# Every SBUF tile begins at a multiple of 128 bytes

**Trace summary.** One profiled execution on the slowest core, in us unless ns is written; L12 is line 12 of the kernel. 1 busy time (PEld: TensorE's weight loads), 2 busy tenths in 40 slices (PEclk: granted clock), 3 DMA queues, 4 the chain that ended last, 5 costly groups with the idle time before them and its releaser, 6 DMA issues.

```text
span 2400.0 us, 26432 instructions
## 1 busy us (share of the span) xinstructions
PE 2275.3 (95%) x10458; PEld 1838.0 (77%) x10458; DVE 1459.4 (61%) x1900; ACT 1154.4 (48%) x1667; POOL 351.9 (15%) x294
## 2 busy tenths in 40 slices
PE   8999988999999989889999999978999999989998
PEld 6887777788788777777887887547887788777886
DVE  6655655555565567555555776876555555576555
ACT  6544555444455457555444443234444444454443
POOL 0002001100100120101003952721001100211001
PEclk9999999999999999999999999989999999999999
DMA  7656433455565552335656665215655666425553
GB/s 262 196 183 208 137 122 118 157 185 184 179 213 181 166 181 84 119 120 178 189 181 196 188 184 172 82 50 184 186 185 163 189 185 187 153 88 185 184 184 122
DMA packets 111148, 396.59 MB, mean 165 GB/s; under 512 B 13232, under 2 KB 14000, under 8 KB 110896
## 3 DMA queue, kind: packets, MB, share of 16 engines
q1 hardware_dynamic: 111024, 394.90, 52.0%
HBM read 393.80 MB, written 1.05 MB: 165 GB/s over the span
## 4 chain that ended last, share of the span: by engine, by line
PE 81%; DVE 11%; POOL 4%; ACT 3%; issue 1%; DMA 1%; SPq 0%; POOLq 0%; DVEq 0%; ACTq 0%
PE bank L548 25%; PE bank L550 24%; PE bank L549 24%; POOL wlo L2559 3%; PE bank L607 2%; DVE wlo L1697 2%; PE bank L596 1%; ACT whi L1116 1%; DVE X L1850 1%; DVE X L1853 1%; PE bank L665 1%; PE bank L651 1%; PE bank L889 0%; PE bank L640 0%; DMA raw<-in_w_x_kv 0%
## 5 line engine op out<-in xcount | busy, mean ns | idle before, releaser
L1697 DVE TENSOR_TENSOR wlo<-raw,whi 128x1024 fp32r<-128x1024 f32 (+2 forms) x659 | 824.2, 1254 | 529.4 <-ACT whi L1116 522.4
L1116 ACT ACTIVATE whi<-raw 128x1024 fp32r<-128x1024 f32 (+2 forms) x718 | 754.7, 1054 | 562.6 <-PE bank L550 556.6
L548 PE MATMUL bank<-whi,XH 128*128 128x512 f32 (+2 forms) x1840 | 733.9, 399 | 22.3 <-DVE root L1794 8.5
L550 PE MATMUL bank<-whi,XL 128*128 128x512 f32 (+2 forms) x1840 | 717.9, 390 | 0.0
L549 PE MATMUL bank<-wlo,XH 128*128 128x512 f32 (+2 forms) x1840 | 717.1, 390 | 0.0
L548 PEld LDWEIGHTS bank<-whi,XH 128*128 128x128 f32 x1840 | 349.7, 190 | 105.6 <-issue 17.4
L2559 POOL TENSOR_TENSOR wlo<-raw,whi 128x1024 fp32r<-128x1024 f32 x59 | 150.6, 2580 | 1845.8 <-ACT whi L1116 1845.8
L550 PEld LDWEIGHTS bank<-whi,XL 128*128 128x128 f32 x1840 | 348.9, 190 | 72.9
L549 PEld LDWEIGHTS bank<-wlo,XH 128*128 128x128 f32 x1840 | 350.0, 190 | 65.9
L548 PE MATMUL bank<-whi,HH 128*128 128x512 f32 x704 | 279.4, 397 | 0.0
L549 PE MATMUL bank<-wlo,HH 128*128 128x512 f32 x704 | 277.6, 394 | 0.0
(11 more groups left out here) (410 smaller groups left out, 2197.4 us busy)
## 6 DMA issues: line engine op xcount, KB each, us to landing
raw<-in_w_w SPq DMA_DIRECT2D x264, 512.0 KB, 3.6
raw<-in_w_gu_pre SPq DMA_DIRECT2D x88, 512.0 KB, 3.8
raw<-in_w_gu_post SPq DMA_DIRECT2D x88, 512.0 KB, 3.6
raw<-in_w_dn_pre SPq DMA_DIRECT2D x44, 512.0 KB, 3.5
raw<-in_w_dn_post SPq DMA_DIRECT2D x44, 512.0 KB, 3.5
raw<-in_w_x_kv SPq DMA_DIRECT2D x32, 512.0 KB, 3.6
raw<-in_w_sbg_in SPq DMA_DIRECT2D x20, 512.0 KB, 3.7
raw<-in_w_x_q SPq DMA_DIRECT2D x16, 512.0 KB, 3.7
```

The source lines that it names most:

```text
L548: pe.e.matmul(o, xh, hi[:, k, :], start=kt == 0, stop=False)
L550: m = pe.e.matmul(o, xl, hi[:, k, :], start=False, stop=kt == kts - 1)
L1116: act.e.activation(whi[v % SPLIT][:, 0:n], raw[v % RAW][:, 0:n], ACT.Copy).then_inc(*hi_ok.did(v))
L1697: dve.e.tensor_tensor(wlo[v % SPLIT][:, 0:n], raw[v % RAW][:, 0:n], whi[v % SPLIT][:, 0:n].bitcast(F32), ALU.subtract).then_inc(*lo_ok.did(v))
```

**Starting point.**

- time, median of 3 runs: 2406.17 us (2405.87 to 2406.98)
- the profiled execution's own time, and its span: 2401.76 us, 2400.0 us
- busy share: PE, PEld, DVE, ACT, POOL: 95%, 77%, 61%, 48%, 15%
- mean granted clock of TensorE: 0.984
- share of the chain: PE; lines 548, 549, 550: 81%; 25%, 24%, 24%
- matmuls of 512 columns in each of the three lines, by stationary pair: XH/XL 1776, HH/HL 704, MH/ML 128, pl_eh/el 64, xm_oh/ol 64, ml_oh/ol 32, ev_oh/ol 32
- weight stream: 394.90 MB in queue 1, 165 GB/s over the span

**Task.**

```python
def _swiglu(h, w_gu, w_down):
    gate, up = jnp.split(h @ w_gu, 2, axis=-1)
    return (jax.nn.silu(gate) * up) @ w_down

def first_block(x, mem, ...):
    for layer in range(DEPTH):
        x = x + 0.5 * _swiglu(_rmsnorm(x, ...), ...)
        # even layer: stick-breaking attention and gating; odd layer: latent attention
        x = x + mixer(_rmsnorm(x, mix_norm[layer]))
        x = x + _memory_cross_attention(_rmsnorm(x, ...), _rmsnorm(mem, ...), ...)
        x = x + 0.5 * _swiglu(_rmsnorm(x, ...), ...)

def second_block(h, ...):
    for i in range(DEPTH):
        h = layer_norm(DN_ALPHA * h + 0.5 * swiglu(h, ...), ...)
        # even layer: short convolution and a recurrence (s5); odd layer: attention on selected keys
        h = layer_norm(DN_ALPHA * h + mix, ...)
        h = layer_norm(DN_ALPHA * h + 0.5 * swiglu(h, ...), ...)
        h = h + (p[i] @ ple_w_proj[i]) * sigmoid(h @ ple_w_gate[i])
```

**Change tried.** Each tile is followed by a filler tile where its size is no multiple of 128 bytes. Eight tiny tiles become views into one tile of 1600 floats at the very front, and twelve vectors of 16 floats become views into one tile. No instruction is added, left out or put elsewhere in the order.

```diff
--- before.py
+++ after.py
@@ -1,3 +1,4 @@
+import math
 from contextlib import ExitStack
 
 import numpy as np
@@ -19,6 +20,8 @@
 SPLIT = 4
 AHEAD = 3
 RING = 3
+ALIGN = 128
+FIRST = 1600
 NEG = -1.0e30
 GONE = -3.0e38
 ALPHA = 4.0 ** 0.25
@@ -268,7 +271,11 @@
     with ctx:
 
         def sb(name, shape, dt=F32, where=None):
-            return (where or ctx).enter_context(nc.sbuf_tensor(name, shape, dt))
+
+            tile = (where or ctx).enter_context(nc.sbuf_tensor(name, shape, dt))
+            if short := -4 * math.prod(shape[1:]) % ALIGN:
+                (where or ctx).enter_context(nc.sbuf_tensor(name + "_gap", [128, short // 4], F32))
+            return tile
 
         signals = {}
 
@@ -288,6 +295,17 @@
 
 
 
+        cat, cn = consts()[1], consts()[0].shape[1]
+        small_tiles = [("C", [cn]), ("st", [64]), ("part", [2, 2]), ("root", [2]), ("bn", [2, 2, 6]), ("mv", [2, 2]),
+                       ("trig_sn", [2, 40]), ("trig_cs", [2, 40])]
+        together = sb("together", [128, FIRST])
+        views, o = {}, 0
+        for name, s in small_tiles:
+            v = together[:, o:o + math.prod(s)]
+            o += math.prod(s)
+            views[name] = v if len(s) == 1 else v.rearrange("p (a b) -> p a b", a=s[0]) if len(s) == 2 else v.rearrange(
+                "p (a b c) -> p a b c", a=s[0], b=s[1])
+        C, st, part, root, bn, mv, trig_sn, trig_cs = (views[name] for name, _ in small_tiles)
         X = sb("X", [128, 2, D])
         XN = sb("XN", [128, 2, D])
         XH = sb("XH", [128, 8, 256], F32R)
@@ -296,16 +314,7 @@
         whi = [sb(f"whi{i}", [128, UNIT], F32R) for i in range(SPLIT)]
         wlo = [sb(f"wlo{i}", [128, UNIT], F32R) for i in range(SPLIT)]
         gain_sb = [sb(f"gain{i}", [128, D]) for i in range(RING)]
-        cat, cn = consts()[1], consts()[0].shape[1]
-        C = sb("C", [128, cn])
-        st = sb("st", [128, 64])
-        part = sb("part", [128, 2, 2])
-        root = sb("root", [128, 2])
         junk = sb("junk", [128, 2, 512])
-        bn = sb("bn", [128, 2, 2, 6])
-        mv = sb("mv", [128, 2, 2])
-        trig_sn = sb("trig_sn", [128, 2, 40])
-        trig_cs = sb("trig_cs", [128, 2, 40])
         banks = Banks([ctx.enter_context(nc.psum_tensor(f"bank{i}", [128, 512], F32)) for i in range(8)])
         sat, _ = small_at()
         row_of, row_in = {}, {}
@@ -396,7 +405,8 @@
                     s5P = sb("s5_p", [128, 48], F32, s)
                     s5T = sb("s5_T", [128, 2, 16, 256], F32, s)
                     names = ["dt", "mag", "th", "tm", "sn", "cs", "abr", "abi", "den", "fre", "fim", "t1"]
-                    s5v = {n: sb("s5_" + n, [128, 16], F32, s)[:, :] for n in names}
+                    s5all = sb("s5_v", [128, 192], F32, s)
+                    s5v = {n: s5all[:, 16 * i:16 * i + 16] for i, n in enumerate(names)}
                     s5tmp = sb("s5_tt", [128, 8, 128], F32, s)
                     abS1 = sb("ab_s1", [128, 20], F32, s)
                     abS2 = sb("ab_s2", [128, 2048], F32, s)
```

**Effect.** About level: a run takes 0.24% less time than it did.

| | before | after |
|---|---|---|
| median of 11 executions | 2403.55 us | 2399.24 us |
| lowest to highest | 2401.46 to 2406.98 us | 2391.01 to 2400.93 us |
| profiled execution's own time, and its span | 2401.76 us, 2400.0 us | 2400.93 us, 2399.1 us |
| mean granted clock of that execution | 0.984 | 0.978 |

The ratio is 0.9976, with a 95% interval of 0.9967 to 0.9985: faster, clear of noise, by 4.3 us in the medians, where 18 us were forecast (2388 us against the 2406.17 us of the three executions then known).

A forecast was written before the change was run, and what follows sets the result against it. TensorE was taken to bound the kernel; 2712 matmuls at 6.7 ns gave 18.2 us, with small amounts lost at split waits and perhaps gained in transposes and attention, so 2388 us, between 2380 and 2397.

The forecast's parts named there:

- TensorE bounds the kernel, so a shorter matmul shows in the time: Whole kernel: TensorE is busy 95% of the span and holds 81% of the chain of waits, nearly all in matmul triples.
- A start address shows in a matmul's duration, by 6.7 ns: Matmul triples: back to back, 226.7 ns a matmul on XH against 233.3 ns on HH, put down to start addresses.
- What counts is a stationary operand at a multiple of 128 bytes: Matmuls: a stationary operand off a multiple of 128 bytes costs 6.7 ns a matmul, which the change removes.
- The change brings all operands to a multiple of 128: Tiles behind the tiny ones: mostly 96 bytes past a multiple of 128 before; the change removes the cost of such offsets.
- The sum, 18.2 us: Hidden, memory and attention tiles: 2712 matmuls at 6.7 ns each, 18.2 us saved; a little goes back at waits for splits.
- The hidden stages: Feed-forward products on HH and HL: seven of eight stages, 1848 matmuls, gain 6.7 ns each; 12.4 us.
- The two memory attentions' outputs: Matmuls on xm_oh/ol: 192 of them gain 6.7 ns each; 1.3 us.
- the gates of the second block's layers: Matmuls on pl_eh/el: 192 of them gain 6.7 ns each; 1.3 us.
- the memory's own stages: Matmuls on MH and ML: 384 of them gain 6.7 ns each; 2.6 us.
- The small transposes: Small transposes, together with the attention matmuls: may give one or two us beyond the 18.2 us.
- The clock was left out, a term put at nothing: Whole kernel: the forecast had no term for time at the lower clock.
- The way to a slower time, that XH and the weights need a multiple of 4096 bytes: XH, XL, whi, wlo move by 6400 bytes; 5,500 matmuls lose 6.7 ns each, about 2425 us; slower had chance 0.02.

**Why the prediction was right and wrong.**

Forecast was 2388 us, 18.2 us below the 2406.17 us of the three executions then known; measured were 2399.24 us, 4.3 us below the 2403.55 us of all eleven. The direction held, the size did not. Two steps missed it: the sum was too large by 8 us, and time at the lower clock, put at nothing, took most of the other 6.

**TensorE bounds the kernel, so a shorter matmul shows in the time: right.** With XH and XL moved by 32 bytes and the weights by 128, so that the 5328 matmuls on XH and XL got slow, the kernel took 2431.55 us against 2405.87. In the kernel after, six of the eight hidden stages (the products on HH and HL, one for each feed-forward part), from the first matmul of one to that of the next stage, got shorter by 1.3 to 1.7 us each, 9.2 us together.

**A start address shows in a matmul's duration, by 6.7 ns: right.** In the fourth hidden stage the time from one matmul's start to the next fell from 233.3 ns before to 226.7 after.

**What counts is a stationary operand at a multiple of 128 bytes: wrong.** What counts is that the stationary and the moving tile begin at the same place modulo 256 bytes. With the weights, and all that lies behind them, moved by 128 bytes, XH and XL, not moved and still at a multiple of 128, rose from 389 to 395 ns, and the kernel took 2428.79 us against 2405.56. The two trace groups that I had compared, 389 ns for tiles at 0 and 395 for tiles at 96 past a multiple of 128, could not tell the two conditions apart: every fast tile of the kernel before also lay at 128 modulo 256, where the weights lie. For the time of this change the wrong condition counts little, 0.3 us (next step); but with fillers that put the fifth hidden pair at a multiple of 128 bytes that pair still took 395 ns.

**The change brings all operands to a multiple of 128: wrong, by 3.2 us of the sum.** I had rounded the tiles to 32 bytes in counting their places before, but not the tiles and fillers of the change. The first hidden pair came to 64 past a multiple and gained nothing (63.35 us before and after), where 1.8 were counted on. The fifth, fast before, came to 32 past one and lost 1.4 us (65.21 to 66.60 us). The pair ahead of the even layer's output product came to a multiple of 256 while the weights lie at 128, and lost 0.3 us. A kernel with these three put at the place of the weights took 2389.20 us (0.9937, interval 0.9925 to 0.9949), inside the range that was forecast for the change.

**The sum, 18.2 us: too large by 8 us at an equal clock; this step failed.** Two profiled executions with 76 to 77 us at the lower clock each, one before and one after, span 2400.0 and 2390.0 us. The hidden stages were to give 12.4 us and gave 7.9 (six times a gain, once nothing, once a loss). The two memory attentions' outputs were to give 1.3 us and gave 0.8, the gates of the second block's layers 1.3 and 0.8, the latent attention's output 0.6 and 0.4; the memory's own stages were to give 2.6 and gave 0.65 in two of their three stretches, while the third got 1.2 us longer, at a granted clock of 0.92 against 1.00 before. PE waited 4.1 us for splits at the start of these stretches in both executions, so no longer wait explains it; what kept these stages from giving more is not shown. The small transposes, which, with the attention matmuls, were to add one or two us, kept their durations (272 ns for the 352 transposes of the feed-forward parts, before and after).

**The clock was left out, a term put at nothing: this step failed too, and it is most of the rest.** Of the 10.0 us, 4.3 were seen in the medians. The kernel after ran with a mean granted clock of 0.978 to 0.981 in ten of its eleven timed executions, 2395.04 to 2400.93 us, and took 2391.01 us in the one at 0.985. In one profiled execution it spent some 106 us at 1.2 GHz, in another some 76, and took 9.1 us more for it, with the same instructions and nearly the same idle time of PE (119.2 and 120.2 us). Timed a second time, with other executions and a mean clock of 0.982 for both kernels, its median lay 9.8 us below that of the kernel before (2395.76 against 2405.56). So no part of the program took the gain back; the low end was a matter of how often a wait of PE was followed by the lower clock. The kernel before, too, came out better in the first set, by 2.0 us (2403.55 against 2405.56); whether its clock was higher there is not shown, as the clock of only one of those executions is known. So the kernel after lay above the forecast range (2380 to 2397 us) in one set and inside it in the other, with not a byte changed.

So the main cause of the measured outcome is this: six hidden pairs and the smaller pairs, some 2,400 matmuls, came to the place of the weights modulo 256 bytes, which took up to 6.7 ns off each and some 12 us off their stages; two hidden pairs were missed, one of them to its loss of 1.4 us; and of the 10.0 us that remain at an equal clock, the medians of the first set of executions show 4.3, at a mean clock that differed from execution to execution.

**The way to a slower time, that XH and the weights need a multiple of 4096 bytes: did not come.** Both moved by 6400 bytes, a multiple of 256, and kept 389 ns; they moved together. In the built program they had not been at a multiple of 4096 but 128 bytes past one, as the first tile begins at 16512.

**What to carry to other kernels.**

Where TensorE is the bound and matmuls follow each other without a gap, compare the time from start to start between stages of one shape: 3% between two of them can be an address. Place the stationary and the moving tile at the same offset modulo 256 bytes, and read the places from the built program, not from the declarations: an allocator's rounding can undo a filler. When two conditions fit the rows equally (a multiple of 128, or the same place as the other operand), say so in the range, and move the operand that would tell them apart.

**What the runs showed of the hardware that was not expected.**

- From start to start a matmul of 512 float32r columns took 227 ns where both tiles began at the same place modulo 256 bytes, and 233 ns where the stationary tile began 32, 64, 128, 160 or 224 bytes behind the moving one, modulo 256. One pair at 192 was in between (229 ns), and 96 did not occur. At the full clock and without a wait this holds for every pair in all eight traces. The period is not longer than 256: the fifth hidden pair of the kernel before lies 256 bytes from the weights modulo 512, and it is fast. What in the memory or its ports does this is not shown.
- The Trainium skill, "TensorE: Matmul & The Clock Gate", section "Step-by-step: what each phase is for", says that TensorE has two independent read ports to SBUF, so that loading the next stationary tile takes no read bandwidth from the running matmul. No run here shows the ports; but a matmul's pace did depend on where the two tiles lay to each other, by 6.7 ns, so for this kernel the measurement decides.
- The same wait of PE, 2.02 us, was followed by matmuls some 425 ns apart in one execution and some 230 ns apart in another of the same program. The Trainium skill, same page, section "What's actually happening", says that the phase of the clock's monitor isn't tied to the start of a kernel. The two executions agree with that; they don't show the monitor.
